# Moving the segment differences of a state-space scan from ScalarE to VectorE, and taking the attention product block by block

## The diff under test

In attention the scores are scaled by ScalarE's exponential instead of in the query's norm weight, so the row maximum is scaled by an instruction of its own; the product of attention output and gate is taken for each block of 128 queries, two steps behind its scores, instead of once for each head; and the third pair's rotation moves from the step of unit 33 to that of unit 29. In SSD six differences of a chunk, with a clamp at zero, move from ScalarE to VectorE; the last column of the exponentials is copied by VectorE instead of computed by ScalarE; and the fourth transpose goes to the bank of the other three (T) instead of O, and VectorE takes it out instead of ScalarE. Hunks that only rename signals and counts are cut.

```diff
@@ -84,13 +84,11 @@
         put(18 + 4 * p, "head_sum", p)
         put(19 + 4 * p, "head_apply", p, 0)
         put(20 + 4 * p, "head_apply", p, 1)
-        if p < 2:
-            put(21 + 4 * p, "rotate", p)
+        put(21 + 4 * p, "rotate", p)
     for p in range(3):
         put(16 + 4 * p, "proj", p)
     for u in range(28, 54):
         put(u, "attend", u - 28)
-    put(33, "rotate", 2)
     for s in range(8):
         put(54 + 2 * s, "ssd_a", s)
         put(56 + 2 * s, "ssd_b", s)
...
@@ -639,7 +637,7 @@
                                 pe.wait_ge(acs48_ready.sem, acs48_ready.at(layer, 1))
                             else:
 
-                                pe.wait_ge(o_taken.sem, o_taken.at(layer, m // 4))
+                                pe.wait_ge(o_taken.sem, o_taken.at(layer, m))
                             for kb in range(qb + 1):
                                 last = full(O[:, qb * P:(qb + 1) * P], value[:, kb, hh * P:(hh + 1) * P],
                                             probT[m % 2][:, kb * P:(kb + 1) * P], kb == 0, kb == qb)
...
@@ -650,13 +648,11 @@
                         pe.wait_ge(xb_ready.sem, xb_ready.at(layer, 5 * g + 5))
                         if s == 0:
                             pe.wait_ge(probT_taken.sem, probT_taken.at(layer, 24))
-                            pe.wait_ge(o_taken.sem, o_taken.at(layer, HEADS))
                         else:
                             pe.wait_ge(ssd_in.sem, ssd_in.at(layer, s))
                         b = slice(c * P, c * P + P)
-                        for i in range(3):
+                        for i in range(4):
                             nc.tensor.transpose(T[0][:, i * P:(i + 1) * P], xb[g][:, i, b], ident)
-                        nc.tensor.transpose(O[:, 384:512], xb[g][:, 3, b], ident)
                         full(T[1][:, 0:P], xb[g][:, 3, b], xb[g][:, 4, b]).then_inc(ssd_turned.sem, 1)
                     elif name == "ssd_b":
                         s = args[0]
...
@@ -873,7 +869,7 @@
                             if n >= 2:
 
                                 act.wait_ge(probT_done.sem, probT_done.at(layer, n - 1))
-                            a(exp_done, prob[n % 2][:, 0:width], S[n % 2][:, 0:width], ACT.Exp,
+                            a(exp_done, prob[n % 2][:, 0:width], S[n % 2][:, 0:width], ACT.Exp, scale=SCALE,
                               bias=negm, accum_out=rsum)
                         if 1 <= n <= 24:
                             m = n - 1
...
@@ -894,19 +890,11 @@
                         act.wait_ge(acsb_loaded.sem, acsb_loaded.at(layer, 16 * (s + 1)))
                         if s:
                             act.wait_ge(ssd_y.sem, ssd_y.at(layer, s))
-                        g, c = s // NT, s % NT
-                        for h in range(GH):
-                            one = acst[:, 12 * c + 6 * g + h:12 * c + 6 * g + h + 1]
-                            nc.scalar.activation(mt[:, h, :], acsb[:, h, :], ACT.Relu, scale=-1.0,
-                                                 bias=one).then_inc(seg_pos.sem, 1)
                         act.wait_ge(dte_in.sem, dte_in.at(layer, s + 1))
-                        a(None, cd, acsb[:, :, P - 1], ACT.Exp)
                         a(dte_exp, dte, dte, ACT.Exp)
                         a(ecs_exp, ecs[:, :, :], acsb[:, :, :], ACT.Exp)
-                        act.wait_ge(ssd_turned.sem, ssd_turned.at(layer, s + 1))
-                        a(None, btok[:, :], O[:, 384:512], ACT.Copy)
-                        act.wait_ge(seg_pos.sem, seg_pos.at(layer, GH * (s + 1)))
-                        a(seg_exp, mt[:, :, :], mt[:, :, :], ACT.Exp, scale=-1.0)
+                        act.wait_ge(seg_in.sem, seg_in.at(layer, s + 1))
+                        a(seg_exp, mt[:, :, :], mt[:, :, :], ACT.Exp)
                     elif name == "ln_var":
                         act.wait_ge(conv_sum.sem, conv_sum.at(layer, 2))
                         rsqrt(conv_r, rckv[:, :], M[:, :], CONV_WIDTH, 1)
...
@@ -1051,7 +1039,6 @@
 
                     dve.wait_ge(params_ready.sem, params_ready.at(layer, 1))
                     ts(None, par("scw", 0, 10 * SSD_K + 10), par("scw", 0, 10 * SSD_K + 10), 0.5, ALU.mult)
-                    ts(None, par("qn", 0, 2), par("qn", 0, 2), SCALE, ALU.mult)
 
                 def x_lo(k, layer):
 
...
@@ -1244,11 +1231,13 @@
                             dve.wait_ge(scores_done.sem, scores_done.at(layer, n + 1))
                             diag = S[n % 2][:, qb * P:(qb + 1) * P]
                             tt(None, diag, diag, mask, ALU.add)
-                            d(max_ready, nc.vector.tensor_reduce(negm, S[n % 2][:, 0:width], AX_X, ALU.max, negate=True))
-                        if n >= 5 and n % 4 == 1:
-                            h = n // 4 - 1
-                            dve.wait_ge(o_done.sem, o_done.at(layer, n - 1))
-                            tt(o_taken, xg[:, h, :], O[:, :], xg[:, h, :], ALU.mult)
+                            d(None, nc.vector.tensor_reduce(rmax, S[n % 2][:, 0:width], AX_X, ALU.max))
+                            ts(max_ready, negm, rmax, -SCALE, ALU.mult)
+                        if 2 <= n:
+                            m = n - 2
+                            h, q = m // 4, slice((m % 4) * P, (m % 4 + 1) * P)
+                            dve.wait_ge(o_done.sem, o_done.at(layer, m + 1))
+                            tt(o_taken, xg[:, h, q], O[:, q], xg[:, h, q], ALU.mult)
                         if n < 24:
                             if n >= 6:
                                 convolve(2)
...
@@ -1268,9 +1257,14 @@
                         if s:
                             dve.wait_ge(ssd_y.sem, ssd_y.at(layer, s))
                         tt(dte_in, dte, acsb[:, :, P - 1], acst[:, own_t], ALU.subtract, go=True)
+                        for h in range(GH):
+                            one = acst[:, 12 * c + 6 * g + h:12 * c + 6 * g + h + 1]
+                            ts(seg_in if h == GH - 1 else None, mt[:, h, :], acsb[:, h, :], one, ALU.subtract, 0.0,
+                               ALU.min, go=True)
                         convolve(1)
                         dve.wait_ge(ssd_turned.sem, ssd_turned.at(layer, s + 1))
                         x3 = lambda ap: ap.rearrange("p (h q) -> p h q", h=GH)
+                        d(None, nc.vector.tensor_copy(btok[:, :], T[0][:, 384:512]), go=True)
                         tt(None, cbm[:, :], T[1][:, 0:P], until, ALU.mult, go=True)
                         tt(None, x3(xdt[:, :]), x3(T[0][:, 0:GH * SSD_P]),
                            dt48[:, own_t].unsqueeze(2).to_broadcast([P, GH, SSD_P]), ALU.mult)
...
@@ -1278,6 +1272,7 @@
                         tt(None, x3(xw[:, :]), x3(xdt[:, :]), dte.unsqueeze(2).to_broadcast([P, GH, SSD_P]), ALU.mult,
                            go=True)
                         dve.wait_ge(ecs_exp.sem, ecs_exp.at(layer, s + 1))
+                        d(None, nc.vector.tensor_copy(cd, ecs[:, :, P - 1]))
                         tt(None, ecs[:, :, :], ecs[:, :, :], xb[g][:, 4, b].unsqueeze(1).to_broadcast([P, GH, P]),
                            ALU.mult, go=True)
                         dve.wait_ge(seg_exp.sem, seg_exp.at(layer, s + 1))
```

More of the change, by code:

```diff
@@ L378, in hybrid_kernel @@
         o_done = sig("o_done", 24)
-        o_taken = sig("o_taken", HEADS)
+        o_taken = sig("o_taken", 24)
         tap3_done = sig("tap3_done", 10)
@@ L385, in hybrid_kernel @@
         ecs_exp = sig("ecs_exp", 8)
-        seg_pos = sig("seg_pos", 8 * GH)
+        seg_in = sig("seg_in", 8)
         seg_exp = sig("seg_exp", 8)
@@ L408, in hybrid_kernel @@
                    acs_ready, acs48_ready, proj_taken, sq_part, sq_ready, head_r, qk_ready, max_ready, exp_done,
-                   rinv_ready, prob_ready, o_taken, xb_ready, dte_in, dte_exp, ecs_exp, seg_exp, ssd_in,
+                   rinv_ready, prob_ready, o_taken, xb_ready, dte_in, dte_exp, ecs_exp, seg_in, seg_exp, ssd_in,
                    ssd_taken, conv_sum_in, conv_r, ln_centred, ln_scaled, pw_in, pw_lo, pw_taken, ssd_sq, ssd_r, branch_ready)
@@ L455, in _ @@
                         if s == 0:
-                            pool.wait_ge(o_taken.sem, o_taken.at(layer, HEADS))
+                            pool.wait_ge(o_taken.sem, o_taken.at(layer, 24))
                         else:
@@ L688, in _ @@
                         if f == 0:
-                            pe.wait_ge(o_taken.sem, o_taken.at(layer, HEADS))
+                            pe.wait_ge(o_taken.sem, o_taken.at(layer, 24))
                             pe.wait_ge(conv_r.sem, conv_r.at(layer, 1))
```

## What the kernel has to compute

```python
SEQ, DEPTH, MLA_HEADS, Q_BLOCK = 512, 2, 6, 128
SSD_HEADS, SSD_GROUPS, SSD_CHUNK = 12, 2, 128

def one_block(args):                       # attention, for each head and block of 128 queries
    qi, i = args
    sc = jnp.einsum('bqhd,bkhd->bhqk', qi, k) * scale
    sc = jnp.where(mask[None, None], sc, -jnp.inf)
    p = jax.nn.softmax(sc, axis=-1)
    return jnp.einsum('bhqk,bkhd->bqhd', p, v)
...
o_mla = mla_mixer(...) * jax.nn.silu(g_mla)
...
a_cs = jnp.cumsum(dtc * a_neg.reshape(g, r), axis=2)           # SSD, in chunks of 128
seg = a_cs[:, :, :, None] - a_cs[:, :, None, :]
decay = jnp.exp(jnp.where(causal, seg, -jnp.inf))
cb = jnp.einsum('bclgn,bcsgn->bclsg', cc, bc)
y_diag = jnp.einsum('bclsg,bclsgr,bcsgrp->bclgrp', cb, decay, xdt)
decay_to_end = jnp.exp(a_cs[:, :, -1:] - a_cs)
states = jnp.einsum('bclgn,bclgr,bclgrp->bcgrpn', bc, decay_to_end, xdt)
chunk_decay = jnp.exp(a_cs[:, :, -1])
```

## The kernel as it stood

| what | value |
|---|---|
| time, median of 3 runs | 1618.98 us (1618.13 to 1619.09) |
| time of the profiled execution | 1618.13 us |
| its span | 1616.0 us |
| busy: PE, DVE, ACT, POOL | 1552.6, 1031.9, 652.0, 44.6 us |
| busy DVE, 280 to 420 us (attention, first layer) | 123.65 of 140 us |
| busy PE, DVE, ACT, 420 to 545 us (first chunks, first layer) | 115.20, 108.67, 62.20 of 125 us |

### Its profile

One profiled execution on the slowest core, in us unless ns is written; L12 is line 12 of the kernel. 1 busy time (PEld: TensorE's weight loads), 2 busy tenths in 40 slices (PEclk: granted clock), 3 DMA queues, 4 the chain that ended last, 5 costly groups with the idle time before them and its releaser, 6 DMA issues.

```text
span 1616.0 us, 18431 instructions
## 1 busy us (share of the span) xinstructions
PE 1552.6 (96%) x7062; PEld 1236.3 (77%) x7062; DVE 1031.9 (64%) x1528; ACT 652.0 (40%) x983; POOL 44.6 (3%) x86
## 2 busy tenths in 40 slices
PE   6999999999998999999999999999999899999997
PEld 5877777777776777888877877777777678778885
DVE  6545764889898776543455457668998985673231
ACT  6445443334444534211244455433444444351110
POOL 0000000000000000101000000000000000001100
PEclk9999999999999999999999999999999999999999
DMA  5322232222233313445422223211122232225441
GB/s 216 92 92 87 79 92 66 78 66 66 75 103 99 102 59 101 150 138 156 137 98 75 91 79 103 80 66 66 66 78 85 95 108 85 80 89 166 145 140 65
DMA packets 44423, 158.12 MB, mean 98 GB/s; under 512 B 5521, under 2 KB 5809, under 8 KB 44337
## 3 DMA queue, kind: packets, MB, share of 16 engines
q1 hardware_dynamic: 36720, 129.64, 24.6%
q0 software_dynamic: 6464, 23.12, 5.0%
q10 hardware_dynamic: 1152, 4.19, 0.7%
HBM read 148.50 MB, written 8.44 MB: 97 GB/s over the span
## 4 chain that ended last, share of the span: by engine, by line
PE 79%; DVE 11%; ACT 5%; issue 2%; DMA 1%; DVEq 0%; SPq 0%; POOL 0%; ACTq 0%; POOLq 0%
PE acc L491 17%; PE acc L493 17%; PE acc L492 17%; PE S L496 5%; PE S L491 4%; PE S L492 4%; PE S L493 4%; PE T L493 2%; PE T L492 2%; PE T L491 2%; DVE wlo L998 2%; ACT whi L744 2%; DVE xb L989 2%; PE O L496 2%; PE T L631 1%
## 5 line engine op out<-in xcount | busy, mean ns | idle before, releaser
L491 PE MATMUL acc<-hhi,whi 128*128 128x512 f32 (+1 forms) x1504 | 605.5, 403 | 22.9 <-DVE wlo L998 22.9
L998 DVE TENSOR_TENSOR wlo<-stage,whi 128x1024 fp32r<-128x1024 f32 (+3 forms) x252 | 300.5, 1197 | 470.1 <-ACT whi L744 468.3
L493 PE MATMUL acc<-hhi,wlo 128*128 128x512 f32 (+1 forms) x1504 | 591.2, 393 | 0.0
L492 PE MATMUL acc<-hlo,whi 128*128 128x512 f32 (+1 forms) x1504 | 591.1, 393 | 0.0
L744 ACT ACTIVATE whi<-stage 128x1024 fp32r<-128x1024 f32 (+3 forms) x252 | 259.6, 1035 | 487.0 <-PE acc L493 270.5
L491 PEld LDWEIGHTS acc<-hhi,whi 128*128 128x128 f32 (+1 forms) x1504 | 284.7, 189 | 87.0 <-DVE wlo L998 25.0
L493 PEld LDWEIGHTS acc<-hhi,wlo 128*128 128x128 f32 (+1 forms) x1504 | 284.1, 189 | 62.9
L492 PEld LDWEIGHTS acc<-hlo,whi 128*128 128x128 f32 (+1 forms) x1504 | 284.9, 189 | 61.8 <-issue 3.3
L1046 DVE SCALAR_TENSOR_TENSOR cacc<-glu,pv,cacc 128x512 f32<-128x512 f32 x240 | 171.7, 749 | 4.5
L491 PE MATMUL S<-hhi,whi 128*128 128x512 f32 x192 | 75.5, 393 | 0.0
L493 PE MATMUL S<-hhi,wlo 128*128 128x512 f32 x192 | 74.7, 389 | 0.0
(11 more groups left out here) (229 smaller groups left out, 1592.5 us busy)
## 6 DMA issues: line engine op xcount, KB each, us to landing
stage<-weights SPq DMA_DIRECT2D x236, 512.0 KB, 3.4
y_features<-xg POOLq DMA_DIRECT2D x32, 256.0 KB, 4.2
acsb<-acs_rows POOLq DMA_DIRECT2D x16, 384.0 KB, 4.1
xg<-x_features ACTq DMA_DIRECT2D x8, 512.0 KB, 11.2
xr<-x_features POOLq DMA_DIRECT2D x16, 256.0 KB, 4.2
xr<-y_features POOLq DMA_DIRECT2D x16, 256.0 KB, 4.1
stage<-weights SPq DMA_DIRECT2D x8, 256.0 KB, 2.6
stage<-weights SPq DMA_DIRECT2D x4, 384.0 KB, 3.0
```

Source lines behind the costliest of these rows:

```text
L491: nc.tensor.matmul(out, a, c, start=start, stop=False)
L492: nc.tensor.matmul(out, a, d, start=False, stop=False)
L493: return nc.tensor.matmul(out, b, c, start=False, stop=stop)
L998: nc.vector.tensor_tensor(wlo[u % RING][:, 0:w], stage[u % STAGE][:, 0:w], whi[u % RING][:, 0:w].bitcast(F32), ALU.subtract).then_inc(lo_d ...
```

## Timing with the edit

Slower: a run takes 1.1% more time than it did.

The changed kernel took 1636.37 us (median of 4 runs, 1632.85 to 1638.46) against 1618.56 us before: a ratio of 1.0108, with a 95% interval of 1.0089 to 1.0128, or about 18 us. The execution profiled after took 1634.22 us, with a span of 1632.4 us.

A forecast was written before the change was run, and what follows sets the result against it. VectorE's chain of waits through each layer's first four chunks was taken as the bound, despite TensorE being 96% busy. About 5 us a layer, 2 x 5 = 10 us, with attention cancelling and rotation free, gave 1629 us, range 1620 to 1639.

The forecast's parts named there:

- Its case for a faster kernel: Scan: added operations fill VectorE's waits, earlier splits shorten the chain, first transposes skip the product wait; about 1614 us, chance 0.12.
- VectorE, not TensorE, is late in the first four chunks of the scan: State-space scan: added VectorE work costs 1.5 to 1.9 us a chunk on the chain, about 5 us a layer.
- The first chunk hides most of the added work: First chunk of each layer: it waits for ScalarE anyway, so most of the 1.5 to 1.9 us is hidden.
- A 128x128 difference takes about 0.24 us, less when issued back to back: Six subtractions a chunk moved to VectorE: about 0.24 us each, between operations of 183 and 547 ns.
- The last four chunks of a layer have room: Scan, last four of eight chunks a layer: the work added to VectorE was put at no cost.
- In attention the short scalings and the products block by block cancel: Attention: 0.35 us more a step, mostly idle time, 0.4 us a layer, against a last product 0.4 us shorter.
- ScalarE's lighter load isn't worth anything: Scan chunks: ScalarE loses about 2.5 us of work a chunk, without gain, as it is not last there.
- The rotation moved to an earlier step stays within slack: Third pair's rotation, moved to an earlier step: claimed to stay within slack, adding nothing to the sum.

## Review

### Why the time ended inside the range, and which step of the forecast failed

The kernel went from 1618.56 to 1636.37 us, 18 us slower, for two causes of about equal size. Each was undone alone. With the third pair's rotation back where it was, 1627.54 us: 8.8 us. With the state-space part back as it was, 1627.28 us: 9.1 us. With both undone, so that only the attention edits remain, 1616.71 us, not different from before (ratio 0.9984 to 1.0003). The forecast of 1629 us, with a range of 1620 to 1639 us, had the direction and one of the two causes. That the time still fell inside the range is in part luck: nothing in the sum stood for the other cause, and only the width of the range covered it. Its case for a faster kernel came true in one part, without a gain: TensorE's wait for the attention product (4.6 us) is gone, but its wait for the last operand of the chunks grew from 5.1 to 16.1 us.

- *VectorE, not TensorE, is late in the first four chunks of the scan, and every operation added there lengthens the time: about 5 us a layer.* This held. A chunk took 15.43 us before and 16.90 us after, 1.47 us more, just under the estimate of 1.5 to 1.9 us. The first chunk hides most of the added work, as forecast: from its first operation on VectorE to the start of mt, the last operand that TensorE waits for in a chunk, it took 4.31 us before, 1.29 us of it waiting for ScalarE, and 4.45 us after. From mt of the first chunk to mt of the fourth the first layer took 45.8 us before and 50.1 us after. Undoing the part gave back 9.1 us, where the forecast had 10. The average hides this: TensorE is busy for 115 of the 125 us from 420 to 545 us, and still the chain of waits runs through VectorE, as the splits that feed TensorE stand behind the chunk's work in VectorE's order.
- *A 128x128 difference takes about 0.24 us, less when issued back to back.* It was 0.28 us by the record, but six of them took 1.26 us from the first start to the last end, so a start every 0.2 us. The six are most of the cost: with them alone back on ScalarE the kernel took 1629.19 us, 7.2 us less, and a chunk lasted 15.73 us, 1.17 us less. The Trainium skill (VectorE: DVE Perf Modes, on the TRN2 errata) says that operations from SBUF pay a fixed cost for each instruction. The trace agrees: 164 ns for six columns, 280 ns for 128, 546 ns for 512.
- *The last four chunks of a layer have room.* This held: with the differences on ScalarE in the first four chunks only, 1626.41 us, no worse than with all eight there (1629.19 us).
- *In attention the short scalings and the products block by block cancel.* This held for the time, but not by the terms of the sum, so it is partly luck. Alone on the kernel before these edits made no measurable difference. Their cost was put at 0.4 us a layer, from 0.35 us a step (0.18 and 0.30 us for the two new operations, less 0.17 us for the old one, are 0.31 us); TensorE's wait for the softmax grew by 1.2 us a layer. The gain was put at 0.4 us a layer for the shorter last product, and the wait for it shrank by just that (4.6 to 3.8 us over both layers); the wait for mt shrank by another 1.65 us a layer, which the sum did not have.
- *ScalarE's lighter load isn't worth anything.* This held: ScalarE lost 36 us of busy time and the kernel got slower; with the six differences given back to it the kernel got faster (1629.19 us).
- *The rotation moved to an earlier step stays within slack.* This is the step that failed: it was put at 0 and measured 8.8 us. Of these, 6.5 us are TensorE's wait for the softmax, which fell from 12.6 to 6.1 us with the rotation back. VectorE did have idle time in that step and the next, but behind the row maximum, and the rotation was put ahead of it. The six operations pushed the mask from 245.44 to 249.79 us, and with it the exponential, the reciprocal and the scaled probabilities. Before, those ended at 247.67 us, 2.2 us ahead of TensorE's transposes at 249.84 us: that was all the slack in that execution, against 4.35 us. The transposes started at 252.26 us, 2.4 us later. The same operations in the same step, behind the step's attention work, leave the time at 1627.39 us, as if the rotation hadn't been moved. So neither the amount of work nor the choice of step costs the time, but the place in VectorE's order.

These are the lines of the kernel before (VectorE's mask; ScalarE's scaled probabilities, the last thing that the transposes need; and VectorE's idle time behind, in brackets):

```profile
245.44 0.30 DVE L980 TENSOR_TENSOR S<-S,const 128x128 f32<-128x128 f32 x1
247.16 0.51 ACT L732 ACTIVATE prob<-prob,cols 128x256 f32<-128x256 f32 x1
249.70 1.23 DVE L998 TENSOR_TENSOR wlo<-stage,whi 128x1024 fp32r<-128x1024 f32 x1 [2.57 <-ACT whi L744]
257.26 1.23 DVE L998 TENSOR_TENSOR wlo<-stage,whi 128x1024 fp32r<-128x1024 f32 x1 [4.56 <-ACT whi L744]
```

The 2.4 us at the transposes are not the whole delay: from 224 to 295 us TensorE fell back by 5.2 us. Its clock has a part in that. The chain of waits after, behind the 3.96 us wait (start, us):

```profile
253.37 0.43 PE acc L489
...
257.21 0.43 PE acc L489
```

Matmuls of 512 columns, which start 0.23 us apart elsewhere, start 0.43 us apart here, until 257 us; the delay grew by 2.5 us over them. But the kernel before had such a stretch too, a few microseconds earlier, which the changed kernel had not. The lines are these (us, busy time and instructions of PE, PEld, DVE, ACT and POOL, granted clock, DMA share, GB/s), first before, then after:

```profile
241.00:245.00 4.00, 4.00 (x11) 3.22 (x12) 2.11 (x3) 1.66 (x2) 0.00 (x0) 0.57 0.17 24
250.00:258.00 8.00, 8.00 (x34) 5.51 (x34) 2.60 (x5) 2.62 (x5) 0.00 (x0) 1.00 0.20 66
```

```profile
241.00:245.00 4.00, 3.98 (x18) 3.34 (x19) 2.08 (x3) 1.70 (x2) 0.00 (x0) 1.00 0.21 23
250.00:258.00 8.00, 5.74 (x16) 4.72 (x17) 3.44 (x10) 3.96 (x9) 0.00 (x0) 0.57 0.23 66
```

So the changed kernel reached the scores of this step 1.6 us sooner (246.65 against 248.26 us), lost 3.96 us in the wait and 2.5 us behind it: the wait itself is the main part, and the clock adds about 0.9 us net.

The Trainium skill (TensorE: Matmul & The Clock Gate, What's actually happening) says that the array's clock is 1.2 or 2.4 GHz, by how busy the engine was of late. The trace agrees that there are two speeds (starts 0.23 or 0.43 us apart), but the lower one did not follow each wait: it stood behind waits of 1.71 us (before, at 241 us) and 3.96 us (after), and not behind one of 1.95 us (after, at 241 us).

What stays open: how the 18 us divide to a microsecond. The two parts undone give 17.9 us in sum, but their intervals are about 3 us wide each, and the granted clock moves by some microseconds between profiles of these kernels. The two copies moved to VectorE together lengthen a chunk by 0.3 us (15.73 us with the differences alone back on ScalarE, against 15.43 us before); how that divides between them was not measured.

### What to carry to other kernels

Slack has a place. Idle time of an engine that runs its list in order helps only work that is put where the idle time is: for a piece of work moved to another step, look up the first instruction behind it that another engine waits for, and how early that one's result was ready (here 2.2 us, against 4.35 us put ahead of it). And of two engines, give work to the one for which the rest waits less: here ScalarE, not VectorE, could carry the differences, in the four chunks where it mattered. TensorE's busy share, the highest of all, does not tell this; the chain of waits does.

### What the runs showed of the hardware that was not expected

Two waits of about one length, at the same place of the same list of matmuls, left TensorE at two speeds. Behind 1.71 us at 241 us the kernel before ran matmuls of 512 columns 0.43 us apart until 244.5 us; behind 1.95 us there the changed kernel ran them 0.23 us apart. Behind its next wait, of 3.96 us, they started 0.43 us apart until 257 us, which cost 2.5 us beyond the wait. So a wait can cost more than its own length, and its length alone did not tell here whether it would.
